# Fourteen instead of ten experts of layer 0, and 26 instead of 24 of layer 1, cast to bf16 in DRAM ahead of their use

## The chip, the cores and the metric

The kernel runs on all eight NeuronCores of one Trainium2 chip. Each core takes 2048 of the 16,384 positions (a quarter of one of two sequences) and runs the whole program on them; no core sends anything to another. The metric is the device time in microseconds of the slowest core. Lower is better.

## The reference

Two layers, each with a token mixer and then a mixture of experts. Layer 0 mixes with sliding-window attention (window 128, 16 query and 4 key heads, rotary, sinks), layer 1 with a chunked gMLP. After each mixer comes a hierarchical mixture with 32 SwiGLU experts, of which every token uses two:

```python
for i in range(DEPTH):
    h = x * (1 + sc_m) + sh_m
    y = sliding_window_sink_attention(h, ...) if i % 2 == 0 else chunked_spatial_gating(h, ...)
    x = layer_norm(DEEPNORM_ALPHA * x + (1 + gt_m) * y, ...)
    h = x * (1 + sc_f) + sh_f
    y = hierarchical_moe(h, ..., moe_w_gate_up[i], moe_w_down[i])
    x = layer_norm(DEEPNORM_ALPHA * x + (1 + gt_f) * y, ...)
```

The weights of one expert are 1024 x 512 (gate and up) and 256 x 1024 (down), given in f32 and used in bf16.

## The kernel before, in words

The program is one list of instructions per engine, written as Python generators: `pe_program`, `act_program`, `dve_program`, `pool_program`, `sp_program`. Semaphores carry all order between engines. Four stages follow each other; the times are those of the profiled core.

**Attention, up to about 548 us.** 16 tiles of 128 positions. In tile `t` the adaLN weights `adaP` are also loaded, 512 KB of bf16 at a time, two per tile, by POOL (`rest`, L1969) into two buffers, each after PE has used the one before it. SP stores the normalised tile in DRAM (`xh`, L2169). From three of the seven adaLN groups SP also stores a row of 1024 values in 4-byte pieces (`mod`, L2162), in tile 3, tile 13 and tile 15.

**Experts of layer 0, about 548 to 925 us** (`experts`, L930 for PE, L2042 for POOL, L2238 for SP). For each of 32 experts in turn POOL gathers its rows from `xh` by index (L2045), PE transposes them, computes gate, up (L958) and down (L972), DVE scales the result, and POOL scatters the rows to `ys` (L2055). The weights lie in `W`, four slots of 1.5 MB; `wslot` says which. Expert `e + 3` is loaded when PE is through with expert `e - 1`. There are two ways to load one:

- `load_expert` of POOL (L1979): from `moe_w`, f32 in DRAM (3 MB), turned into bf16 (1.5 MB) on the way. POOL's DMAs all go through queue 0.
- `load_expert` of SP (L2188): from `wb`, an internal DRAM tensor that holds bf16 already. SP's DMAs go through queue 1.

Which way is taken is in the lists `CAST[0]` and `CAST[1]`. For each expert in such a list, POOL has issued `cast(l, ex)` in an earlier stage (L1974): one DMA from `moe_w` to `wb` that reads 3 MB and writes 1.5 MB. A cast waits only for the cast eight places before it. PE's wait before L958 is for the one semaphore or the other.

**gMLP of layer 1, about 925 to 1510 us.** Steps `i` from -13 to 78; four steps are a tile (`t, cb = divmod(i, 4)`). PE multiplies by `win`, the spatial weights and `wo2` (12 MB of bf16 in all, cast on load by POOL at L2085 and L2107 at the start of the stage). SP loads `xd` and two rows of `ys` per tile and stores `xd` and `xh`.

**Experts of layer 1, about 1510 to 1825 us**, like those of layer 0; the experts 0 to 5 are preloaded in six places. Then a tail of adding and normalising to 1917 us.

**Where the casts stand in POOL's program.** In the attention loop `for t in range(NT + 4)`, one cast per `t` from `t = 2`, between the two `rest` loads of the tile; at `t = 15` it stands before the loads of experts 0 and 1, and experts 2 and 3 follow after the last tile. In the gMLP loop one cast at each step `i` from 4 on with `i % 5` 0 or 2, so at 5, 7, 10, 12 and so on; the 24th is at step 62.

```python
casts = iter(CAST[0])
for t in range(NT + 4):
    ...
    if t >= 2:
        n = next(jobs, None)
        if n is not None:
            rest(n + 2)
        ex = next(casts, None)
        if ex is not None:
            cast(0, ex)
```

Of the kernel before, what the change touches and what calls it, by code (L numbers as in the profile page):

```python
# [22 lines left out]
NE = 32  # L23
# [5 lines left out]
GROUP_END = {t0 + n - 1: g for g, (t0, n) in enumerate(GROUPS)}  # L29
EARLY = [(j, nb) for j in (1, 0, 2, 4, 3) for nb in range(4)]  # L30
REST = [(l, j, nb) for l, j in ((0, 5), (1, 1), (1, 0), (1, 4), (1, 3), (1, 2), (1, 5)) for nb in range(4)]
CAST = [[ex for ex in range(4, NE) if ex % 3 == 2] + [31], [ex for ex in range(NE) if ex % 4 != 3]]
MOD_ROW = {(0, 5): 3, (1, 2): 0, (1, 5): 1}


# [64 lines left out]
def make(told, kept):  # L100
# [45 lines left out]
    with es:  # L146
# [219 lines left out]
        def rows_of(d):  # L366
            return d.rearrange("c p n -> p c n")
# [276 lines left out]
        def pe_program(pe):  # L644
# [285 lines left out]
            def experts(l, hook):  # L930
# [14 lines left out]
                def gate_up(e, up):  # L945
# [5 lines left out]
                    if up == 0:  # L951
                        pe.wait_ge(*(ld_wb if e in CAST[l] else ld_w)[s].at(l, e))
                    for f in range(2):
# [978 lines left out]
        def pool_program(pool):  # L1932
# [43 lines left out]
            def load_expert(l, ex):  # L1976
                if ex not in CAST[l]:
                    s, v = wslot(l, ex)
# [32 lines left out]
            jobs = iter(range(len(REST)))  # L2011
            casts = iter(CAST[0])
            for t in range(NT + 4):
# [3 lines left out]
                if t >= 2:  # L2017
# [3 lines left out]
                    ex = next(casts, None)  # L2021
# [74 lines left out]
            experts(0, hook0)  # L2096
            casts = iter(CAST[1])
            for i in range(-13, 4 * NT + 15):
                t, cb = divmod(i, 4)
                if i == -12:  # L2100
                    for c in range(1, 4):
                        load_win(c)
                    pool.wait_ge(*pe_dn.at(0, LAST, 1, 1))
                    for c in range(4):
                        load_win(4 + c)
                        turn = wide("wout", c)
                        pool(pool.queue.dma_start(out=wo2[c], in_=rows_of(woutP_d[c]))).then_inc(*turn)  # L2107
                if i >= 4 and i % 5 in (0, 2):
                    ex = next(casts, None)
                    if ex is not None:  # L2110
                        cast(1, ex)
                if cb == 2 and 0 <= t - 1 < NT:
                    tile_rsqrt(1, t - 1)
                if cb == 3 and 0 <= t + 1 < NT:
                    rsqrt("v", t + 1, rstdg[:, (t + 1) % 2:(t + 1) % 2 + 1], mvg[:, (t + 1) % 2, 1:2])
                if cb == 3 and 0 <= t + 3 < NT:
                    tile_rsqrt("g", t + 3)
# [352 lines left out]
```

## Time and profile before

| | before |
|---|---|
| median of three runs | 1912.41 us (1907.94 to 1940.55) |
| the profiled execution | 1918.26 us |
| its span, slowest core (core 3) | 1917.2 us |
| spans of the eight cores | 1890.9 to 1917.2 us |
| PE, DVE, ACT, POOL busy | 66%, 65%, 34%, 25% of the span |
| queue 0 (POOL's), queue 1 (SP's) | 63.7% and 25.9% of 16 engines' span |
| casts `wb<-moe_w` | 34 |
| loads `sb_W<-moe_w` and from `wb` | 30 and 34 |

The span runs from the first to the last instruction of the slowest core. The sixteen DMA engines of a core serve both queues; a DMA share of 1 in a window means that the packets that started in it took all 16 engines' time. MB and GB/s count bytes as written, so a load from f32 into bf16 counts 1.573 MB although it reads twice that. A wait is put down to what released it.

### The profile page before, as it was taken

To read this page: it belongs to the slowest core of one execution; us is meant where nothing else is said; L and a number is where in the kernel's file an instruction comes from. 1 tells how busy PE (TensorE), PEld (TensorE's weight loads), DVE (VectorE), ACT (ScalarE), POOL (GpSimd) and SP (SyncE) were. 2 spreads that over 40 slices of the span, in tenths; PEclk is the share of its full clock that TensorE was granted. 3 is DMA by queue.
4 is the path that set the end of the run, shared out by engine and by line. 5 is a ranking of instruction groups with operands and counts; after the bars stand their busy time and mean duration, and the time that the engine had idled before them with its cause. 6 is when DMAs were issued, how large, how long until landed. Compare 5 with 4: busy or idle time off the path is not lost.

```text
span 1917.2 us, 26416 instructions; the slowest of 8 cores (1890.9 to 1917.2 us)
## 1 busy us (share of the span) xinstructions
PE 1264.6 (66%) x9719; PEld 771.0 (40%) x9719; DVE 1250.7 (65%) x2718; ACT 646.6 (34%) x1255; POOL 482.1 (25%) x579
## 2 busy tenths in 40 slices
PE   1578786778536466367258998888986286678700
PEld 1244443444234344245124544444443264556500
DVE  3366485767756556365367777777767675568579
ACT  1345453544322122122033544435443232223233
POOL 2141010100134334343201110111101253346245
PEclk9889888899768788678679999999998597889855
DMA  9989997755869999999997999999987879889995
GB/s 160 190 149 157 96 131 99 114 89 56 89 134 231 237 226 236 230 216 236 208 205 141 154 168 148 167 159 156 164 121 120 262 179 296 284 254 270 260 326 206
DMA packets 112586, 350.95 MB, mean 183 GB/s; under 512 B 31010, under 2 KB 31010, under 8 KB 107957
## 3 DMA queue, kind: packets, MB, share of 16 engines
q0 software_dynamic: 72160, 194.72, 63.7%
q1 hardware_dynamic: 40282, 154.36, 25.9%
q8 instruction: 84, 1.38, 0.3%
q14 instruction: 60, 0.49, 0.1%
HBM read 442.92 MB, written 154.15 MB: 311 GB/s over the span
## 4 chain that ended last, share of the span: by engine, by line
DMA 34%; DVE 29%; PE 26%; issue 5%; ACT 2%; POOL 2%; another core or an unknown queue 1%; DVEq 0%; SPq 0%; POOLq 0%; ACTq 0%
DMA sb_W<-moe_w 16%; PE bank L958 6%; PE bank L698 4%; DMA ys<-sb_hT,sb_slots 3%; PE bank L1061 3%; DMA sb_A<-adaP 3%; DMA sb_W<-attn_w_qkvP 3%; DMA sb_fmb<-post_ln_bT 2%; PE bank L972 2%; DVE sb_x L1918 2%; PE bank L1013 2%; DVE sb_hT L1879 2%; DMA sb_x<-gmlp_w_inP 2%; PE bank L1024 2%; DMA xh<-sb_hT 2%
## 5 line engine op out<-in xcount | busy, mean ns | idle before, releaser
L958 PE MATMUL bank<-sb_hT,sb_W 128*128 128x256 bf16 x1984 | 277.9, 301 | 164.5 <-DMA sb_W<-moe_w 159.3
L958 PEld LDWEIGHTS bank<-sb_hT,sb_W 128*128 128x128 bf16 x1984 | 207.8, 108 | 207.0 <-issue 166.6
L1733 DVE TENSOR_SCALAR sb_hT<-bank,sb_H 128x256 bf16<-128x256 f32 x256 | 126.7, 536 | 182.4 <-PE bank L940 175.8
L1247 ACT ACTIVATE sb_hT<-bank,sb_H 128x256 bf16<-128x256 f32 x256 | 130.4, 562 | 237.7 <-PE bank L940 224.0
L1943 POOL TENSOR_TENSOR sb_rstdt<-sb_mvt,sb_eps_t 128x1 f32<-128x1 f32 x48 | 8.9, 185 | 490.0 <-DVE sb_mvt L1464 489.9
L1061 PE MATMUL bank<-sb_W,sb_Z 128*128 128x512 bf16 x512 | 130.9, 402 | 0.0
L1013 PE MATMUL bank<-sb_x,sb_Z 128*128 128x512 bf16 x512 | 124.9, 388 | 6.4 <-DVE sb_cact_rep L1831 3.7
L1257 ACT ACTIVATE sb_R<-bank 128x512 f32<-128x512 f32 x64 | 38.2, 597 | 269.0 <-PE bank L958 250.6
L1024 PE MATMUL bank<-sb_x,sb_Z 128*128 128x512 bf16 x512 | 122.7, 383 | 6.9 <-DMA sb_x<-gmlp_w_inP 6.9
L972 PE MATMUL bank<-sb_W,sb_R 128*128 128x512 bf16 x496 | 120.1, 384 | 0.1
L2045 POOL DMA_INDIRECT sb_hT<-xh,sb_slots x64 | 69.2, 1081 | 191.8 <-PE bank L940 115.2
L2055 POOL DMA_INDIRECT ys<-sb_hT,sb_slots x88 | 93.5, 1062 | 92.0 <-DVE sb_hT L1753 76.1
L698 PE MATMUL bank<-sb_W,sb_hT 128*128 128x512 bf16 x384 | 116.4, 458 | 0.0
L1753 DVE TENSOR_TENSOR sb_hT<-bank,sb_gtbf 128x512 f32<-128x512 f32 x176 | 109.1, 681 | 7.0 <-DMA ys<-sb_hT,sb_slots 6.1
L1823 DVE BATCH_NORM_STATS2 sb_Z<-sb_hT 128x6 f32<-128x512 f32 x64 | 44.4, 694 | 75.7 <-ACT sb_hT L1274 72.7
L1176 ACT ACTIVATE sb_xnb<-sb_hT,sb_nmr,sb_rstdt 128x1024 bf16<-128x1024 f32 x24 | 29.8, 1240 | 185.7 <-DVE sb_nmr L1468 185.7
L1741 DVE TENSOR_TENSOR sb_R<-sb_R,bank 128x512 bf16<-128x512 f32 x64 | 43.8, 685 | 64.0 <-PE bank L958 37.2
L1403 DVE TENSOR_TENSOR sb_tA<-sb_qk,sb_cosT 128x640 f32<-128x640 f32 (+1 forms) x34 | 30.0, 883 | 79.5 <-PE bank L744 56.0
L1024 PEld LDWEIGHTS bank<-sb_x,sb_Z 128*128 128x128 bf16 x512 | 50.1, 99 | 69.0 <-DMA sb_x<-gmlp_w_inP 8.8
L940 PE MATMUL bank<-sb_ident,sb_hT 128*128 128x128 bf16 x512 | 47.4, 238 | 43.5 <-DMA sb_hT<-xh,sb_slots 29.9
L1013 PEld LDWEIGHTS bank<-sb_x,sb_Z 128*128 128x128 bf16 x512 | 49.4, 100 | 64.2 <-issue 8.4
L1148 ACT ACTIVATE sb_W<-bank 128x512 bf16<-128x512 f32 x128 | 70.8, 618 | 4.5 <-PE bank L744 4.5
(283 smaller groups left out, 2755.6 us busy)
## 6 DMA issues: line engine op xcount, KB each, us to landing
wb<-moe_w POOLq DMA_DIRECT2D x34, 1536.0 KB, 27.0
sb_W<-wb SPq DMA_DIRECT2D x32, 1536.0 KB, 14.9
sb_W<-moe_w POOLq DMA_DIRECT2D x30, 1536.0 KB
sb_W<-ys SPq DMA_DIRECT2D x64, 512.0 KB, 9.9
sb_A<-adaP POOLq DMA_DIRECT2D x30, 512.0 KB, 11.6
sb_x<-xin SPq DMA_DIRECT2D x16, 512.0 KB, 10.7
xd<-sb_x SPq DMA_DIRECT2D x16, 512.0 KB
sb_x<-gmlp_w_inP POOLq DMA_DIRECT2D x8, 1024.0 KB, 35.7
```

What stands on the lines that cost most here:

```text
L698: pe(pe.queue.matmul(banks[nb][:], hsrc[:, k, :], Wqkv[:, k, nb * 512:(nb + 1) * 512], start=(k == 0), stop=False))
L958: ins = pe(pe.queue.matmul(banks[b][:, f * 256:(f + 1) * 256], wgu[:, k, fc:fc + 128], hTe[i][:, k, :], start=(k == 0), stop=(k == 7)))
L972: ins = pe(pe.queue.matmul(banks[b][:], actx[e % 2][:, c, j * 128:(j + 1) * 128], wdn[:, c, nb * 512:(nb + 1) * 512], start=(c == 0), stop ...
L1013: pe(pe.queue.matmul(banks[b][:], hTg[t % 3][:, k, :], win[cb][:, k, :], start=(k == 0), stop=False))
L1024: pe(pe.queue.matmul(banks[b][:], hTg[t % 3][:, k, :], win[4 + cb][:, k, :], start=(k == 0), stop=False))
L1061: ins = pe(pe.queue.matmul(banks[OB[nb]][:], gatedT[i % 2][:, j, :], wo2[cb][:, j, nb * 512:(nb + 1) * 512], start=(cb == 0 and j == 0), s ...
L1148: act(act.queue.activation(out=PT[g % 2][:, blk, :], in_=banks[4 + blk][:], func=AF.Exp, scale=0.125)).then_inc(*act_at.next("PT", t, g, blk))
L1247: ins = act(act.queue.activation(out=hTe[e % 2][:, k, :], in_=banks[0][:, k2 * 256:(k2 + 1) * 256], func=AF.Identity, scale=H1[haff][:, k: ...
L1733: ins = dve(dve.queue.tensor_scalar(out=hTe[e % 2][:, k, :], in0=banks[1][:, k2 * 256:(k2 + 1) * 256], scalar1=H1[haff_i][:, k:k + 1], sca ...
L1753: dve(dve.queue.tensor_tensor(out=y[:, j, nb * 512:(nb + 1) * 512], in0=banks[4 + 2 * j + nb][:], in1=gtbf[:, nb * 512:(nb + 1) * 512], op ...
L2045: pool(pool.queue.indirect_dma_start(out=hrow[e % 4][:, j, :], out_offset=None, in_=xh_d, in_offset=bass.IndirectOffsetOnAxis(ap=slots[:, ...
L2055: pool(pool.queue.indirect_dma_start(out=ys_d, out_offset=bass.IndirectOffsetOnAxis(ap=slots[:, 2 * e + j:2 * e + j + 1], axis=0), in_=ysb ...
```

## The change

`CAST[0]` goes from the ten experts 5, 8, 11, 14, 17, 20, 23, 26, 29, 31 to the fourteen odd ones 5, 7, 9 ... 31. `CAST[1]` goes from the 24 experts with `ex % 4 != 3` to the 26 with `ex % 5 != 3`; those still loaded from f32 are 3, 8, 13, 18, 23 and 28. In the gMLP loop the first place for a cast is now step 0 and the second step 2, ahead of step 5. Nothing else is touched: the loops of POOL, SP and PE read the same lists.

```diff
--- before.py
+++ after.py
@@ -29,7 +29,7 @@
 GROUP_END = {t0 + n - 1: g for g, (t0, n) in enumerate(GROUPS)}
 EARLY = [(j, nb) for j in (1, 0, 2, 4, 3) for nb in range(4)]
 REST = [(l, j, nb) for l, j in ((0, 5), (1, 1), (1, 0), (1, 4), (1, 3), (1, 2), (1, 5)) for nb in range(4)]
-CAST = [[ex for ex in range(4, NE) if ex % 3 == 2] + [31], [ex for ex in range(NE) if ex % 4 != 3]]
+CAST = [[ex for ex in range(5, NE) if ex % 2 == 1], [ex for ex in range(NE) if ex % 5 != 3]]
 MOD_ROW = {(0, 5): 3, (1, 2): 0, (1, 5): 1}
 
 
@@ -2105,7 +2105,7 @@
                         load_win(4 + c)
                         turn = wide("wout", c)
                         pool(pool.queue.dma_start(out=wo2[c], in_=rows_of(woutP_d[c]))).then_inc(*turn)
-                if i >= 4 and i % 5 in (0, 2):
+                if i >= 0 and i % 5 in (0, 2):
                     ex = next(casts, None)
                     if ex is not None:
                         cast(1, ex)
```

## Rows read from the trace of the kernel before

**Rows 1.** The page: DMA share by slice, chain that ended last, bytes in HBM.
```profile
DMA  9989997755869999999997999999987879889995
...
HBM read 442.92 MB, written 154.15 MB: 311 GB/s over the span
...
DMA sb_W<-moe_w 16%; PE bank L958 6%; PE bank L698 4%; DMA ys<-sb_hT,sb_slots 3%; PE bank L1061 3%; DMA sb_A<-adaP 3%; DMA sb_W<-attn_w_qkvP 3%; DMA sb_fmb<-post_ln_bT 2%; PE bank L972 2%; DVE sb_x L1918 2%; PE bank L1013 2%; DVE sb_hT L1879 2%; DMA sb_x<-gmlp_w_inP 2%; PE bank L1024 2%; DMA xh<-sb_hT 2%
```

**Rows 2.** Windows, expert stages: PE, PEld, DVE, ACT, POOL busy; PEclk, DMA share, GB/s.
```profile
600.00:910.00 310.00, 183.24 (x1416) 133.78 (x1413) 177.57 (x276) 64.32 (x127) 120.28 (x116) 0.79 1.01 230
1600.00:1800.00 200.00, 151.52 (x1228) 112.07 (x1226) 141.62 (x226) 54.91 (x108) 92.42 (x88) 0.86 0.94 274
```

**Rows 3.** Waits of PE for weights, 600 to 910 and 1520 to 1815 us.
```profile
PE bank L958 <- DMA sb_W<-moe_w: 104.9, 13, 14.4
...
PE bank L958 <- DMA sb_W<-moe_w: 45.5, 5, 14.9
```

**Rows 4.** Windows at the start of the gMLP stage.
```profile
1015.00:1030.00 15.00, 15.00 (x68) 7.19 (x67) 12.36 (x13) 2.99 (x5) 1.10 (x2) 0.81 0.31 60
1030.00:1060.00 30.00, 28.51 (x164) 14.46 (x162) 23.23 (x41) 11.72 (x23) 6.22 (x11) 1.00 0.88 157
1060.00:1300.00 240.00, 216.73 (x1290) 110.44 (x1288) 180.44 (x392) 107.10 (x211) 27.56 (x59) 0.98 0.99 161
```

**Rows 5.** Windows at the end of the attention stage.
```profile
412.00:458.00 46.00, 38.70 (x384) 22.61 (x383) 30.80 (x88) 21.35 (x42) 2.99 (x7) 0.95 0.32 50
458.00:513.00 55.00, 40.95 (x374) 23.54 (x372) 41.46 (x151) 22.45 (x44) 4.97 (x11) 0.85 0.83 85
```

**Rows 6.** DMA queues and issues: 600 to 910, then 1600 to 1800 us.
```profile
q0 software_dynamic: 18098, 46.49, 75.5%
...
sb_W<-moe_w POOLq DMA_DIRECT2D x16, 1536.0 KB
...
q1 hardware_dynamic: 3837, 30.31, 45.2%
...
sb_W<-wb SPq DMA_DIRECT2D x15, 1536.0 KB
...
sb_x<-xd SPq DMA_DIRECT2D x10, 512.0 KB, 15.0
```

**Rows 7.** Timeline of PE, layer 0's experts: start, length, instructions, wait before.
```profile
672.05 3.57 PE L958 MATMUL bank<-sb_hT,sb_W 128*128 128x256 bf16 x16 [12.07 <-DMA sb_W<-moe_w]
...
708.65 3.57 PE L958 MATMUL bank<-sb_hT,sb_W 128*128 128x256 bf16 x16 [14.02 <-DMA sb_W<-moe_w]
```

**Rows 8.** DMA queue 0, 1100 to 1300 us: packets, MB, share of 16 engines.
```profile
q0 software_dynamic: 4133, 16.21, 70.1%
```

**Rows 9.** Timeline of POOL in the attention: one such instruction per tile.
```profile
328.93 0.18 POOL L1943 TENSOR_TENSOR sb_rstdt<-sb_mvt,sb_eps_t 128x1 f32<-128x1 f32 x1 [9.18 <-DVE sb_mvt L1464]
...
353.68 0.18 POOL L1943 TENSOR_TENSOR sb_rstdt<-sb_mvt,sb_eps_t 128x1 f32<-128x1 f32 x1 [9.18 <-DVE sb_mvt L1464]
...
434.53 0.18 POOL L1943 TENSOR_TENSOR sb_rstdt<-sb_mvt,sb_eps_t 128x1 f32<-128x1 f32 x1 [7.91 <-DVE sb_mvt L1464]
...
458.10 0.18 POOL L1943 TENSOR_TENSOR sb_rstdt<-sb_mvt,sb_eps_t 128x1 f32<-128x1 f32 x1 [7.91 <-DVE sb_mvt L1464]
```

**Rows 10.** Line 2162, `mod<-sb_adfm`: the store of 180.7, then that of 495.0 us.
```profile
DMA to landing us min/median/max: 54.9/54.9/54.9
...
DMA to landing us min/median/max: 30.4/30.4/30.4
```

**Rows 11.** Timeline of POOL at 483.68 us, then the chain that ended last.
```profile
483.68 1.56 POOL L1979 DMA_DIRECT2D sb_W<-moe_w  x2
...
515.22 32.20 DMA xh<-sb_hT
...
560.96 1.07 PE bank L958 x5
```

**Rows 12.** Timeline of POOL at the start of the gMLP stage.
```profile
1025.06 0.19 POOL L1943 TENSOR_TENSOR sb_Z<-sb_Z,sb_eps_t 128x1 f32<-128x1 f32 x1 [33.42 <-DVE sb_Z L1857]
```

## The prediction

> **What bounds the kernel now.** I read the page first: the 16 DMA engines are at 9 tenths in most slices, and the largest share of the chain that ended last is the load of expert weights from their f32 form, `sb_W<-moe_w`, 16% [rows 1]. Then the windows, stretch by stretch: the expert stage of layer 0 runs at a DMA share of 1.01, that of layer 1 at 0.94, with PE busy for 183 of 310 and 152 of 200 us [rows 2]. In the waits of PE, 104.9 us in layer 0 (13 times) and 45.5 us in layer 1 (5 times) are for `sb_W<-moe_w`, and not one of the longer waits is for an expert that was cast (`wb`) [rows 3]. So both expert stages are bound by weight loads. The stages that carry the casts are nearly as full: the gMLP stage is at 0.99 from 1060 to 1300 us [rows 4]. Two gaps stand out: 0.32 from 412 to 458 us, behind the tenth cast of layer 0 [rows 5], and 0.31 from 1015 to 1030 us, ahead of the first cast of layer 1 [rows 4]. The change fills exactly these gaps, and then goes beyond them.
>
> **What is moved.** Six more experts (four in layer 0, two in layer 1) are read as bf16 from `wb` by SP instead of as f32 from `moe_w` by POOL; for each, one cast from DRAM to DRAM is added earlier. In layer 0 one cast goes out per attention tile from tile 2, so the four new ones go out at tiles 12 to 15. In layer 1 the two new ones go out at steps 0 and 2, and the 24 later places stay as they are, each with another expert in it. Both lists run out in time (18 places for 14, 32 for 26), so the change does what it says.
>
> **What one swap gives in an expert stage.** In the 310 us of layer 0 queue 0 took 75.5% = 234 us and carried 16 loads from `moe_w` beside all gathers and scatters: a load is 234 / 16 = 14.6 us of all engines at the very most. In the 200 us of layer 1 queue 1 took 45.2% = 90.4 us for 15 loads of `wb` and ten of `xd`, a third as large: 90.4 / 18.3 = 4.9 us for a `wb` load [rows 6]. A swap so gives at most 14.6 - 4.9 = 9.7 us. The lower end goes by bytes read, which are twice those of `wb`: 9.8 against 4.9, a gain of 4.9 us. Between them stands what PE waits per load: 104.9 / 16 = 6.6 us in layer 0 [rows 3, 6]. There the pattern is two loads from `moe_w` to one from `wb`, with a wait of 12.07 or 14.02 us once in 36.6 us [rows 7]; it becomes one to one. I take 6 us, near the row of the waits and a little under it since the swapped load still moves its bf16 bytes: 4 x 6 = 24 us (bounds 20 and 39). In layer 1 the five waits are 9.1 us each [rows 3]; the engines leave only 6% there, so two loads fewer can't give all of it. I take 7 us, between 4.9 and 9.1: 2 x 7 = 14 us (bounds 10 and 18). Gains: 38 us. PE's own work stays far below the stage's length in both [rows 2], so no compute takes over.
>
> **What one cast costs.** From 1100 to 1300 us the only transfers on queue 0 are casts: 70.1% of 200 us = 140 us for 16.21 MB, 10.3 casts of 1.573 MB, so 13.6 us of all 16 engines each [rows 8]. A swap costs 13.6 and gives 6: it pays only where engines are idle.
>
> **Layer 0, the four casts.** Idle engine time is 0.68 x 46 = 31 us from 412 to 458 and 0.17 x 55 = 9 us from 458 to 513 [rows 5]: 40 us against 54 us of casts. A tile with a cast and nothing else in the way lasts 24.75 us (328.93 to 353.68), one without 23.57 us (434.53 to 458.10) [rows 9]: 1.2 us each, 5 us for four. The loads of `adaP` that share the queue are issued two jobs, that is one tile, ahead; that tile is what hides them, and if a load were to take longer than it, PE's next job would be late by the rest. The strided store `mod<-sb_adfm` isn't so well hidden: with casts around it landed after 54.9 us, at the end of the attention after 30.4 us [rows 10]. One goes out in tile 13 and now meets casts. I add 3 us: 8 us in the attention. The cast of tile 15 is issued just ahead of the loads of experts 0 and 1 (483.68 us) on the same queue, experts 2 and 3 and the first row gathers follow, and PE starts on the first expert at 560.96 us [rows 11]. All stand behind one more cast, so this start moves by up to 13.6 us. A part overlaps the 32.20 us for which the last store of `xh` is waited for [rows 11], since that store is on queue 1. I take 10 us. Together 18 us; bounds 5 + 3 = 8 and 8 + 24 = 32 (24.5 us is what lies between the two `mod` stores).
>
> **Layer 1, the two casts.** POOL has issued everything for the steps below 0 at 991.6 us and then idles for 33.42 us until 1025.06 [rows 12]. Both new casts are issued there back to back, behind the weights of the gMLP on queue 0; the cast of step 5 comes only after 1025.06. POOL waits for nothing new: the guard is for the cast eight back. They cost 27 us of engine time; idle are 0.69 x 15 = 10.3 us and 0.12 x 30 = 3.6 us [rows 4]. The other 13 us are pushed into a stretch at 0.99. PE is busy there for 217 of 240 us [rows 4], so part of the backlog is late without anyone waiting: I take 9 us, bounds 3 and 22. The transfers that become late first are the next `xd` and `ys` loads of SP, and then DVE waits for them, and PE for DVE.
>
> The page HBM Reference of the Trainium skill (section Specifications) speaks against this change: two cores share a stack, and with both streaming each has about 358 GB/s. By its figure a cast (4.72 MB read and written) is an estimated 13.2 us, and a load from `moe_w` (3.15 MB) 8.8 us against 4.4, so a swap gives 4.4 us and takes 13.2; with the 27 us of costs above the sum would be 27 - 26 = +1 us. The trace's 13.6 us for a cast agrees; the waits in its expert stages are larger than this rule's difference.
>
> **The sum.** -24 - 14 + 18 + 9 = -11 us. The profiled execution took 1918.26 us, 1.1 us more than its span and 5.9 us more than the median of 1912.41; I take the difference over to the median: 1912.4 - 11 = 1901 us.
>
> **Rivals.**
> (a) Slower: queue 0 at the start of layer 0's experts. The cast of tile 15 and the `mod` store that it slows act one after the other: the last `xh` store, behind `mod` on SP's queue, lands 24 us late, and the gathers come after it. For it: 54.9 us with casts around [rows 10], and the 32.20 us that already end the stage [rows 11]. Against: queue 0 is busy there before the change too. The added side becomes 8 + 30 + 9 = 47 us against 38: +9, 1921 us. It decides from the point where the added side passes 38 us.
> (b) Faster by more: every load from `moe_w` is a wait of its own, by its latency. Swaps give 4 x 7.5 + 2 x 8.5 = 47, and the gaps take the casts at 8 + 3 plus 4 us: -32, 1880 us. For it: single waits of 12 and 14 us [rows 7]. Against: the share of 1.01 [rows 2].
> (c) No difference: the swaps give only bytes, 20 + 10 = 30, and the casts cost 27: -3, 1909 us.
> (d) Bytes in HBM decide everywhere. A swap adds 3.15 MB, six add 18.9 MB; at the 311 GB/s of the page's HBM line [rows 1] that is 61 us: 1973 us. Against: the two gaps [rows 4, 5]. It is the rule of HBM Reference in the Trainium skill, carried to the whole span.
>
> **How the numbers follow.** Forecast 0.50, (a) 0.17, (b) 0.17, (c) 0.13, (d) 0.03. With all gains high and all costs low the sum is -57 + 11 = -46 us, the other way -30 + 54 = +24 us. The range of 1880 to 1930 us leaves out (d), the far half of (b), and the upper tail of (a). Over 2% faster (38 us, about what a measurement of this kernel can tell from no change) needs more than (b) at its centre: 0.06. Over 2% slower is (d) and a tail of (a): 0.04. Within 2%: 0.90.
>
> **What would show it.** The share from 412 to 458 us rises from 0.32 to about 0.9; tiles 12 to 15 last about 25 us; the first expert matmul comes 12 to 22 us later; from there to the end of layer 0's experts it is 24 us shorter, with PE's wait for `sb_W<-moe_w` near 80 us. The first gMLP tiles last some 3 us longer each; layer 1's waits come four times and sum to some 32 us. I am wrong if the expert stage of layer 0 shrinks by less than 15 us, if its start doesn't move, or if the gMLP stage grows by over 20 us.

## The result and the profile after

The changed kernel takes 1.0163 times the time of the kernel before, 95% interval 1.0120 to 1.0206 (medians 1946.15 and 1919.99 us of four runs each). The ratio is of fast runs alone (the chip has a second, slower state, and the 1940.55 us of the kernel before is more than 1.5% above its fastest run), so it isn't the quotient of these medians. The forecast was 11 us faster, 1901 us; it is about 31 us slower (0.0163 x 1912). The profiled execution took 1936.22 us against 1918.26. The measured time lies above the forecast range of 1880 to 1930 us.

The page of the changed kernel, the same three lines as in [rows 1]:

```profile
DMA  9989997669987999998999999998976969999895
...
HBM read 452.36 MB, written 163.59 MB: 318 GB/s over the span
...
DMA sb_W<-moe_w 13%; PE bank L958 7%; DMA xd<-sb_hT 7%; DMA sb_A<-adaP 4%; PE bank L698 4%; DMA ys<-sb_hT,sb_slots 3%; PE bank L1061 3%; DMA xh<-sb_hT 3%; PE bank L972 2%; DMA sb_W<-attn_w_qkvP 2%; DMA sb_fmb<-post_ln_bT 2%; DVE sb_x L1918 2%; DMA sb_x<-gmlp_w_inP 2%; PE bank L1013 2%; PE bank L940 2%
```

The two gaps are gone (the share is 0.91 from 412 to 458 us and 1.04 from 1015 to 1033), and 18.9 MB more go through HBM. In the chain, the weights have fallen from 16% to 13%, and the stores `xd<-sb_hT`, which weren't among its named parts before, stand there with 7%.

Where the time went is read best stage by stage. The table is worked out from the traces of all eight cores: in each, the first and last matmul of lines 958 and 972 (experts) and of lines 1013 and 1061 (gMLP) bound the stages; each figure is the median over the cores, in us. Between profiles of kernels in which a stage is unchanged it differs by up to 9 us for the start (546.7 to 555.8) and for experts 1 (280.7 to 289.8), by 7 for experts 0 and by 4 for the gMLP (see the table of all runs below).

| | start of layer 0's experts | experts 0 | to gMLP | gMLP | to experts 1 | experts 1 | tail |
|---|---|---|---|---|---|---|---|
| before | 552.4 | 361.9 | 45.1 | 505.4 | 50.8 | 285.3 | 102.0 |
| changed | 576.0 | 347.3 | 44.5 | 524.1 | 50.5 | 272.8 | 102.8 |
| difference | +23.6 | -14.6 | -0.6 | +18.7 | -0.3 | -12.5 | +0.8 |
| forecast | +18 | -24 | | +9 | | -14 | |

The stages add up to +15 us; the profiled executions differ by 18 and the timed medians by more, so this table places half to most of the loss and shows its parts, not the last microsecond.

The windows of the changed kernel on its slowest core, 6 (length; PE, PEld, DVE, ACT, POOL busy; PEclk, DMA share, GB/s), beside [rows 2, 4, 5]:

```profile
412.00:458.00 46.00, 38.72 (x384) 22.50 (x382) 29.91 (x83) 20.55 (x42) 4.57 (x10) 0.95 0.91 117
458.00:513.00 55.00, 39.93 (x369) 23.13 (x367) 40.94 (x147) 21.71 (x44) 5.15 (x11) 0.86 1.02 104
513.00:565.00 52.00, 3.44 (x29) 1.84 (x29) 24.08 (x132) 4.45 (x8) 2.02 (x3) 0.51 1.02 137
600.00:910.00 310.00, 190.94 (x1431) 139.13 (x1431) 182.61 (x281) 64.55 (x128) 115.66 (x115) 0.79 0.97 239
1060.00:1300.00 240.00, 210.30 (x1212) 106.80 (x1210) 170.34 (x350) 98.44 (x192) 30.32 (x61) 0.94 1.00 157
1620.00:1820.00 200.00, 149.96 (x1241) 112.45 (x1242) 138.59 (x222) 55.50 (x110) 91.62 (x85) 0.87 0.95 291
```

From 412 to 458 us the share is 0.91 where it was 0.32, as forecast. From 458 to 565 us it is 1.02 throughout. The expert stage of layer 0 has gone from 1.01 to 0.97: the engines have less to do there, but part of what was freed is idle. That is the first sign of why it shrank by 15 and not by 24 us.

**The start of layer 0's experts.** The chain that ended last, core 6:

```profile
503.92 48.94 DMA xh<-sb_hT
...
552.89 17.42 another core or an unknown queue
...
572.69 2.44 DMA sb_hT<-xh,sb_slots
...
579.72 3.28 PE bank L958 x16
```

In [rows 11] the chain waits 32.20 us for the last store of `xh`, issued at 515.22 us. Here it goes through the store before that one (48.94 us) and a piece without a known cause (17.42 us), in which the last store lands. The landing of the last store itself, issued at 516.9 us:

```profile
DMA to landing us min/median/max: 53.5/53.5/53.5
```

So like against like, it takes 53.5 us instead of 32.2. POOL's timeline shows what stands around it:

```profile
483.88 0.73 POOL L1974 DMA_DIRECT2D wb<-moe_w  x1
484.54 1.60 POOL L1979 DMA_DIRECT2D sb_W<-moe_w  x2
...
513.45 1.57 POOL L1979 DMA_DIRECT2D sb_W<-moe_w  x2
571.27 1.12 POOL L2045 DMA_INDIRECT sb_hT<-xh,sb_slots  x1 [56.24 <-DMA xh<-sb_hT]
```

The cast of tile 15 goes out at 483.88 us, the loads of experts 0 and 1 right behind it, those of 2 and 3 at 513.45. Then POOL is idle for 56.24 us, released by the last `xh` store. On SP's queue this store stands behind `mod<-sb_adfm` and two broadcast loads. `mod` landed 30.4 us after its issue in [rows 10]; changed:

```profile
DMA to landing us min/median/max: 52.9/52.9/52.9
```

This is rival (a), with its row: 52.9 us, near the 54.9 us of tile 3.

**The gMLP.** POOL issued both new casts at once. Their issue, and how long after it they landed:

```profile
998.70 1.56 POOL L1974 DMA_DIRECT2D wb<-moe_w  x2
```

```profile
DMA to landing us min/median/max: 48.2/57.9/67.6
```

They went out as forecast, but landed only 48 and 68 us later. What they slow are SP's transfers of `x`. One `xd` store goes out per tile, so the steps between them are the tiles. SP's timeline before, and then changed:

```profile
1071.09 0.32 SPq L2174 DMA_DIRECT2D xd<-sb_hT  x1
...
1098.09 0.32 SPq L2174 DMA_DIRECT2D xd<-sb_hT  x1
...
1125.11 0.32 SPq L2174 DMA_DIRECT2D xd<-sb_hT  x1
...
1156.10 0.32 SPq L2174 DMA_DIRECT2D xd<-sb_hT  x1
```

```profile
1086.31 0.32 SPq L2174 DMA_DIRECT2D xd<-sb_hT  x1
...
1113.00 0.32 SPq L2174 DMA_DIRECT2D xd<-sb_hT  x1
...
1145.56 0.64 SPq L2174 DMA_DIRECT2D xd<-sb_hT  x1
...
1178.92 0.57 SPq L2174 DMA_DIRECT2D xd<-sb_hT  x1
```

Both views start at the second of the sixteen stores. Before, tiles last 27.0 us until 1125.11, and the first one of 31.0 us comes after that. Changed, the second step shown lasts 32.6 us and the third 33.4. The slow pace begins one to two tiles earlier; at the end of the stage the tiles are the same in both. In the median over the cores, 5 of the 19 us lie ahead of the first `xd` store and 13 in the eight tiles behind it. The store itself shows why the pace is slower. The chain that ended last, before and then changed:

```profile
1098.09 23.26 DMA xd<-sb_hT
```

```profile
1113.00 30.77 DMA xd<-sb_hT
...
1145.56 31.76 DMA xd<-sb_hT
```

SP's program loads `x` for a later tile only when this store has landed: the loads behind the two stores of the changed kernel go out 0.1 us after their landings (1143.89 and 1177.43 us).

**Waits for weights.** PE's waits in the two expert stages, against 104.9 (13) and 45.5 us (5) in [rows 3]:

```profile
PE bank L958 <- DMA sb_W<-moe_w: 98.2, 13, 12.2
...
PE bank L958 <- DMA sb_W<-moe_w: 46.5, 5, 21.0
```

Fourteen loads instead of eighteen follow the first four in layer 0. The cores differ in these counts (11 to 13 waits changed, 13 to 16 before). In the median over the cores and over the whole stage, PE waited 113 us in 14.5 waits before and 96 us in 11.5 changed: fewer waits, each not shorter (7.8 and 8.3 us). In layer 1 it is 55 us in 7 waits and 46 us in 5.

### The profile page after: what moved, and what is told of

Same layout as the page of the kernel before. It is cut to its first block, busy times and chain, and to the rows that moved or that the text cites. A ratio compares the mean times of both kernels' runs of the same rounds, so it can differ in the third digit from the quotient of the medians.

```text
span 1935.1 us, 26422 instructions; the slowest of 8 cores (1893.5 to 1935.1 us)
## 1 busy us (share of the span) xinstructions
PE 1268.8 (66%) x9719; PEld 773.9 (40%) x9719; DVE 1249.8 (65%) x2718; ACT 645.6 (33%) x1255; POOL 476.8 (25%) x579
## 4 chain that ended last, share of the span: by engine, by line
DMA 39%; PE 26%; DVE 25%; issue 4%; ACT 2%; another core or an unknown queue 2%; POOL 1%; SPq 1%; DVEq 0%; POOLq 0%; ACTq 0%
DMA sb_W<-moe_w 13%; PE bank L958 7%; DMA xd<-sb_hT 7%; DMA sb_A<-adaP 4%; PE bank L698 4%; DMA ys<-sb_hT,sb_slots 3%; PE bank L1061 3%; DMA xh<-sb_hT 3%; PE bank L972 2%; DMA sb_W<-attn_w_qkvP 2%; DMA sb_fmb<-post_ln_bT 2%; DVE sb_x L1918 2%; DMA sb_x<-gmlp_w_inP 2%; PE bank L1013 2%; PE bank L940 2%
## 5 line engine op out<-in xcount | busy, mean ns | idle before, releaser
L958 PE MATMUL bank<-sb_hT,sb_W 128*128 128x256 bf16 x1984 | 273.1, 298 | 144.7 <-DMA sb_W<-moe_w 144.7
L1061 PE MATMUL bank<-sb_W,sb_Z 128*128 128x512 bf16 x512 | 137.5, 417 | 0.0
L940 PE MATMUL bank<-sb_ident,sb_hT 128*128 128x128 bf16 x512 | 47.3, 236 | 60.0 <-DMA sb_hT<-xh,sb_slots 47.0
L1403 DVE TENSOR_TENSOR sb_tA<-sb_qk,sb_cosT 128x640 f32<-128x640 f32 (+1 forms) x34 | 30.0, 882 | 80.4 <-PE bank L744 56.5
L1013 PEld LDWEIGHTS bank<-sb_x,sb_Z 128*128 128x128 bf16 x512 | 49.7, 100 | 63.3 <-issue 10.1
L1061 PEld LDWEIGHTS bank<-sb_W,sb_Z 128*128 128x128 bf16 x512 | 51.6, 106 | 55.5 <-issue 17.8
## 6 DMA issues: line engine op xcount, KB each, us to landing
sb_W<-wb SPq DMA_DIRECT2D x38, 1536.0 KB, 13.4
sb_W<-ys SPq DMA_DIRECT2D x64, 512.0 KB, 10.7
```

The source lines that it names most:

```text
L940: ins = pe(pe.queue.matmul(banks[b2][:, k2 * 256 + j * 128:k2 * 256 + (j + 1) * 128], hrow[e % 4][:, j, k * 128:(k + 1) * 128], ident[:], ...
L958: ins = pe(pe.queue.matmul(banks[b][:, f * 256:(f + 1) * 256], wgu[:, k, fc:fc + 128], hTe[i][:, k, :], start=(k == 0), stop=(k == 7)))
L1013: pe(pe.queue.matmul(banks[b][:], hTg[t % 3][:, k, :], win[cb][:, k, :], start=(k == 0), stop=False))
L1061: ins = pe(pe.queue.matmul(banks[OB[nb]][:], gatedT[i % 2][:, j, :], wo2[cb][:, j, nb * 512:(nb + 1) * 512], start=(cb == 0 and j == 0), s ...
```

## The experiments

Each ratio is to the kernel before, run beside it on the same chip, with its 95% interval. The kernel before had a median of 1911 us beside e1 to e3 and m1, and of 1929 to 1930 us beside the others. The stage times are compared with its one profile, of 1918.26 us, so their sums can differ from a ratio by some 10 us. In this table are the stage times of every run, worked out as above:

| run | ratio | start | experts 0 | gMLP | to experts 1 | experts 1 |
|---|---|---|---|---|---|---|
| e1_l0_only | 1.0090 (1.0064 to 1.0117) | 568.5 | 348.0 | 506.9 | 51.4 | 280.7 |
| e2_l1_only | 1.0065 (1.0038 to 1.0093) | 546.7 | 360.1 | 522.6 | 50.2 | 274.9 |
| e3_l1_late | 1.0121 (1.0098 to 1.0143) | 546.9 | 355.1 | 503.5 | 80.4 | 278.5 |
| m1_after_latemod | 1.0121 (1.0083 to 1.0158) | 568.6 | 345.3 | 523.7 | 49.7 | 273.5 |
| n1_gain_only | 0.9876 (0.9814 to 0.9938) | 555.8 | 349.9 | 508.4 | 50.6 | 278.4 |
| n2_cost_only | 1.0225 (1.0178 to 1.0273) | 577.9 | 362.0 | 526.3 | 49.7 | 282.0 |
| c1_two_at_12_13 | 1.0030 (1.0003 to 1.0056) | 582.2 | 347.1 | 507.4 | 49.0 | 284.0 |
| e4_24_early | 1.0122 (1.0078 to 1.0166) | 553.4 | 360.7 | 528.5 | 47.2 | 284.7 |
| k1_gaps | 1.0050 (1.0017 to 1.0082) | 558.5 | 353.7 | 509.8 | 74.1 | 277.9 |
| k2_gaps_latemod | 1.0036 (1.0008 to 1.0064) | 562.7 | 352.1 | 507.5 | 71.5 | 275.2 |
| m3_rows_before_2_3 | 1.0034 (1.0006 to 1.0062) | 563.7 | 357.9 | 509.2 | 53.9 | 289.3 |
| p1_pairs | 0.9975 (0.9945 to 1.0006) | 554.2 | 361.4 | 506.8 | 48.6 | 283.7 |
| k3_12_and_24 | 0.9943 (0.9909 to 0.9978) | 558.2 | 352.7 | 508.3 | 52.7 | 289.8 |
| k4_12_and_22 | 0.9954 (0.9914 to 0.9995) | 554.1 | 354.0 | 506.1 | 53.5 | 297.7 |
| k5_10_and_22 | 1.0036 (1.0003 to 1.0068) | 554.3 | 360.8 | 505.4 | 51.4 | 297.5 |

### The two parts alone

```diff
e1:
-CAST = [[ex for ex in range(4, NE) if ex % 3 == 2] + [31], [ex for ex in range(NE) if ex % 4 != 3]]
+CAST = [[ex for ex in range(5, NE) if ex % 2 == 1], [ex for ex in range(NE) if ex % 4 != 3]]
e2:
+CAST = [[ex for ex in range(4, NE) if ex % 3 == 2] + [31], [ex for ex in range(NE) if ex % 5 != 3]]
-                if i >= 4 and i % 5 in (0, 2):
+                if i >= 0 and i % 5 in (0, 2):
```

> Layer 0's part alone: fourteen casts in the attention, layer 1 as before. Theory A (the late mod store on SP's queue is paced by a queue 0 that never empties, and the last xh store behind it is what ends the attention): tiles 12 to 14 keep their length, the mod store of tile 15 lands after about 53 us instead of 30, the first expert matmul comes about 24 us later (median over the cores), and the expert stage of layer 0 is about 15 us shorter; gMLP and layer 1's experts unchanged within 3 us; the whole about +9 us. Rival B (the two parts disturb one another, or the loss is in the gMLP stage alone): start less than 12 us later, whole at or below the kernel before.

> Layer 1's part alone: 26 casts from step 0, layer 0 as before. Theory A (each added cast takes its full 13.6 us in a stage whose DMA engines are full): gMLP about 18 us longer, layer 1's experts about 13 us shorter, whole about +5 us, layer 0 unchanged within 3 us. Rival B (the gMLP was slowed because layer 0's part had shifted the cores against each other): gMLP less than 8 us longer, whole about 6 us faster than before.

Each part alone loses, 0.9% and 0.65%, and together they make the 1.6%. Rival B is out in both runs. Theory A had every sign, but the whole loses more than it said (17 and 12 us against 9 and 5). Layer 0's part moves the start by 16 us (forecast in this run's expectation: 24) and shortens the experts by 14. Layer 1's part lengthens the gMLP by 17 us and shortens its experts by 10. Neither disturbs the other.

### Gain and cost by themselves

```diff
n1 (lists of the change; casts as before; SP reads a copy that exists):
-            casts = iter(CAST[0])
+            casts = iter(CAST[0][:10])
-            casts = iter(CAST[1])
+            casts = iter(CAST[1][:24])
+                    c = ex if ex in CAST[l][:(10, 24)[l]] else CAST[l][0]
n2 (lists of before; six casts more, read by nobody):
-            casts = iter(CAST[0])
+            casts = iter(CAST[0] + [4, 6, 7, 9])
-            casts = iter(CAST[1])
+            casts = iter([3, 7] + CAST[1])
```

> The load lists of the change (14 and 26 experts from wb), but only the ten and 24 casts of the kernel before, at their old places: experts 25, 27, 29 and 31 of layer 0 take the bf16 weights of expert 5, experts 30 and 31 of layer 1 those of expert 0, so their own casts are left out. Theory A (a swap saves little because the expert stages are held by what all DMAs together have to move, of which a load from wb still takes its share): layer 0's experts 10 to 16 us shorter than before, layer 1's 9 to 14 us, everything else within 4 us of before; whole about 22 to 28 us faster. Rival B (the gain of a swap was as forecast, 24 and 14 us, and the later start or the other casts took part of it back inside the stages): layer 0's experts over 20 us shorter, whole over 34 us faster.

> The load lists of the kernel before, but 14 and 26 casts at the places of the change; the six added ones (experts 4, 6, 7, 9 of layer 0, 3 and 7 of layer 1) write copies that nothing reads. Theory A: first expert matmul 18 to 24 us later than before, gMLP 15 to 19 us longer, experts of both layers within 4 us of before; whole 33 to 43 us slower. Rival B (what costs is the changed reading order of the lists, not the casts): start and gMLP within 6 us of before.

In n1 six experts read another expert's weights, so its output is not the right one; it measures time alone. The swaps without their casts give 1.24% (0.6 to 1.9), 24 us. The two expert stages show 19 of these, 12 us in layer 0 and 7 in layer 1, and all stages together 13, as the profiles differ by 12 us (1906.10 against 1918.26). The casts without the swaps cost 2.25%, 43 us: the start 25.5 us later and the gMLP 20.9 us longer. The difference, about +1.0%, has the sign of the change and, within the intervals, its size. The forecast had 38 gained against 27 spent. Rival B of each run is out.

### What holds the start of layer 0's experts

```diff
m1 (SP's program, on top of the change; with the `late` argument in `rest`, not shown):
                 if t == NT - 1:
-                    sp.wait_ge(*pe_ada.at("r", len(REST) - 1))
-                    load_aset(0)
                 if t == NT:
...
                     bc_load(gtbf[:], mod_d[3:4, :], ld_gt, "f", 0)
+                    sp.wait_ge(*pe_ada.at("r", len(REST) - 1))
+                    load_aset(0)
+                    rest(len(REST) - 1, late=True)
```

> The changed kernel, with SP's last mod store and the two broadcast loads of post_ln moved behind the last xh store. Theory A (the mod store on queue 1 is what delays the last xh store and with it the start of the experts): the last xh store lands by 545 us, the first expert matmul comes 18 to 28 us earlier than in the changed kernel, whole about 20 us faster than the changed kernel. Rival D (queue 0: the row gathers queue behind the loads of experts 2 and 3, which land at about 571 us in any case): xh lands early, but the first expert matmul moves by less than 6 us and the whole doesn't gain.

The move does what it should: in the median over the cores the last `xh` store lands at 520.9 us instead of 563.7, and the first row gathers are issued at 538.4 us instead of 564.6. But PE's first transpose of gathered rows starts at 564.3 us against 564.1 in e1 and 571.4 in the changed kernel. Layer 0's part alone on core 5, first gather of POOL and first transposes of PE (L940):

```profile
554.50 1.13 POOL L2045 DMA_INDIRECT sb_hT<-xh,sb_slots  x1 [47.45 <-DMA xh<-sb_hT]
```

```profile
L940 PE MATMUL bank<-sb_ident,sb_hT x32: 219/312/314, 558.4 to 566.0; 128*128 128x128 bf16 x32
```

and with the store moved, the same core:

```profile
532.25 1.12 POOL L2045 DMA_INDIRECT sb_hT<-xh,sb_slots  x1 [26.95 <-DVE sb_wsel L1541]
```

```profile
L940 PE MATMUL bank<-sb_ident,sb_hT x32: 264/314/314, 557.1 to 565.6; 128*128 128x128 bf16 x32
```

The gather is issued 22 us earlier, is no longer released by `xh` but by DVE, and PE starts 1.3 us earlier: 4 us behind the issue in the first case, 25 in the second. What it waits for stands in queue 0: on all eight cores of m1, PE's first transpose comes 1.3 to 4.0 us after the load of expert 3 has landed, which was issued ahead of the gathers. So there are two limits at nearly the same time, SP's store and queue 0, and queue 0 alone keeps the start where it is. That the store alone would do so too wasn't run. Rival D, queue 0, is what m1 shows, though the start moved by 7.4 us against the changed kernel, where D said less than 6; e1 and the changed kernel, alike in layer 0, also differ by 7.5. That `mod` too is slowed is shown by 52.9 us, but taking it and the two broadcast loads away doesn't free the stage.

```diff
m3 (layer 0's part, late mod store, and in POOL's program):
-            load_expert(0, 2)
-            load_expert(0, 3)
...
                 for e in range(3):
                     fetch(e)
+                if l == 0:
+                    load_expert(0, 2)
+                    load_expert(0, 3)
```

> Layer 0's part with the late mod store, and POOL issues the loads of experts 2 and 3 behind the first six row gathers instead of ahead of them. Theory D (the gathers stand in queue 0 behind those two loads): first expert matmul 12 to 20 us earlier than with layer 0's part alone (568 us in the median), at 550 to 556; experts 2 and 3 are late in turn, so the expert stage is 10 to 20 us longer and the whole hardly moves. Rival G (something else than queue 0, such as the slot table of DVE, sets the start): start within 4 us of 568 us.

With the gathers ahead of those two loads, PE's first transpose comes at 556.7 us in the median, 7.4 us ahead of e1, though the slot table of DVE was ready 11 us later than in e1 (544.5 against 533.1). From table to transpose it is 12.2 us instead of 31 (e1) and 27 (m1, 536.9 to 564.3). The first expert matmul moved by 4.8 us only, below the 12 to 20 expected, and experts 2 and 3 are late in turn (the stage is 10 us longer than in e1). But m3's attention ended later, and 7 of these us were there before the first added cast went out. Counted from the last tile of the attention (POOL's last instruction of line 1943), the first expert matmul comes after these times, medians over the cores:

| before | changed | e1 | n2 | m1 | m3 | c1 | k3 |
|---|---|---|---|---|---|---|---|
| 45.3 | 63.5 | 62.0 | 66.9 | 59.6 | 46.4 | 45.6 | 44.9 |

The runs with layer 0 as before lie between 42 and 46 us. So the added casts cost 17 to 22 us here, moving the store gives back 2 to 4, and moving the gathers ahead of the loads as well gives back another 13: 15.6 us between e1 and m3, inside what theory D said. (The ratios of m3 and e1 differ by more than their stages do; this stays open.)

```diff
c1 (layer 0's part, four casts at two tiles):
-                    ex = next(casts, None)
-                    if ex is not None:
-                        cast(0, ex)
+                    for _ in range(2 if t in (12, 13) else 1):
+                        ex = next(casts, None)
+                        if ex is not None:
+                            cast(0, ex)
```

> Layer 0's part alone, but its last four casts go out two at tile 12 and two at tile 13, none at 14 and 15; layer 1 as before. Theory D (queue 0 is what delays the start: loads of experts 0 to 3 and the row gathers stand behind the cast of tile 15): the start comes 10 to 16 us earlier than with one cast each in tiles 12 to 15, at about 555 us, the experts stay 12 to 14 us shorter, whole 3 to 10 us below the kernel before. Rival E (the engines' total work before the start counts, wherever the casts stand; what the gap cannot take is pushed on): start within 5 us of that with one cast each, about 565 us or later, whole still slower than before.

Both theories missed here. The start is at 582.2 us, later still, but by the table above not for the reason of either: with no cast at tiles 14 and 15, the way from the last tile to the first expert matmul is 45.6 us, as before. The delay arises inside the attention. Waits of PE, 430 to 520 us, core 5:

```profile
PE bank L665 <- DMA sb_A<-adaP: 27.7, 2, 23.9
```

The `adaP` loads are behind two casts in queue 0, PE waits 23.9 us for one of them, and the tile behind the second pair, tile 14, lasts 48 us instead of 25. The cover that the prediction named for these loads, one tile, is just used up by one cast and gone with two. (By its stages this run is some 14 us longer than the profile of the kernel before, by its ratio 6; its profiled execution, 1933.22 us, is near its median of 1935.02, and it is the kernel before that took 1928.62 us beside it and 1918.26 in its profile.)

### Early and late casts in the gMLP

```diff
e3: lists of e2, with
                 if i >= 4 and i % 5 in (0, 2):
e4: lists of before, with
-                if i >= 4 and i % 5 in (0, 2):
+                if i >= 0 and i % 5 in (0, 2):
```

> 26 casts in layer 1, but from step 4 as before, so that the last two go out at steps 65 and 67; layer 0 as before. Theory A (what counts is how many casts the full stage carries, and a cast at the end only pushes what follows): gMLP 0 to 8 us longer, but the way from its last matmul to the first expert matmul 10 to 20 us longer, experts about 13 us shorter; whole within 6 us of the kernel with layer 1's part alone. Rival C (what hurts is the backlog that the two early casts build up and that then stands for the whole stage, slowing every store and load of x): gMLP unchanged within 3 us, whole 5 us or more below the kernel with layer 1's part alone.

> The lists of the kernel before; only the 24 casts of layer 1 start at step 0 instead of 5 and so end at step 57 instead of 62. Theory A (total work of the engines): gMLP within 5 us of before, since what is added at the start is missing at the end, whole within 5 us. Rival C (a backlog of two casts, once built up, stands through the stage and slows every tile): gMLP 12 to 18 us longer, as with 26 casts from step 0, whole 8 us or more slower.

Late, the two casts leave the gMLP alone (503.5 us) but make the way to the experts 30 us longer, where theory A said 10 to 20, and the whole is 0.6% slower than e2, against both theories. Early, 24 casts cost the gMLP as much as 26: 528.5 us. So the total of the stage isn't what counts, against theory A. SP's stores of `xd` in e4:

```profile
1086.32 0.32 SPq L2174 DMA_DIRECT2D xd<-sb_hT  x1
...
1113.32 0.40 SPq L2174 DMA_DIRECT2D xd<-sb_hT  x1
...
1145.50 0.62 SPq L2174 DMA_DIRECT2D xd<-sb_hT  x1
...
1179.72 0.68 SPq L2174 DMA_DIRECT2D xd<-sb_hT  x1
```

The slow steps, 32.2 and 34.2 us, stand where the changed kernel has its 32.6 and 33.4, one to two tiles earlier than before. Rival C named this, and the 23 us measured are above its 12 to 18. And the steps saved at the end, 58 to 62, give back only 3.6 us on the way to the experts. A cast costs by where it stands.

### Why a swap gives only half

```diff
p1 (ten casts; the other four experts take expert 6's bf16 weights; layer 1 as before):
+CAST = [[ex for ex in range(4, NE) if ex % 4 > 1], [ex for ex in range(NE) if ex % 4 != 3]]
+                    c = ex if l or ex in CAST[0][:10] else CAST[0][0]
```

> Fourteen experts of layer 0 from wb, with only ten casts as before (experts 26, 27, 30 and 31 take the bf16 weights of expert 6), but in pairs: 4 and 5 from f32, 6 and 7 from wb, and so on; layer 1 as before. With every second expert the stage was 12 us shorter, while the engines' work had fallen by about 22 us and their share from 1.01 to 0.97. Theory H (with a single f32 load ahead the engines run dry, two in flight keep them full): share back at 1.00 or more, layer 0's experts 18 to 23 us shorter than before. Rival I (the order doesn't matter, the rest is lost in the few steps at the ends of the stage): 10 to 14 us shorter, as with every second one.

From the DMA packets of layer 0's experts (35 us behind the first to 10 us ahead of the last expert matmul, median over the cores), a load from `moe_w` took 10.7 us of the engines and one from `wb` 5.1, so four swaps free 22 us. The stage shrank by 12 in n1, and its share fell from 1.01 to 0.97. (p1, like n1, reads weights of another expert in four places and gives no right output.) In pairs the stage didn't shrink at all (361.4 us), at a share of 0.93: both theories fall. PE's waits in p1, core 5:

```profile
660.19 3.57 PE L958 MATMUL bank<-sb_hT,sb_W 128*128 128x256 bf16 x16 [9.70 <-DMA sb_W<-moe_w]
...
685.02 3.57 PE L958 MATMUL bank<-sb_hT,sb_W 128*128 128x256 bf16 x16 [3.08 <-DMA sb_W<-moe_w]
...
709.22 3.57 PE L958 MATMUL bank<-sb_hT,sb_W 128*128 128x256 bf16 x16 [15.06 <-DMA sb_W<-moe_w]
...
734.88 3.18 PE L958 MATMUL bank<-sb_hT,sb_W 128*128 128x256 bf16 x16 [2.86 <-DMA sb_W<-moe_w]
```

With four slots, a load goes out only when PE frees one, and two f32 loads in a row have to share the time of two experts. PE then waits 9.7 and 15.06 us for one and 3 us for the other, and in the two bf16 experts behind them, which are ready, the engines run dry. Every second expert spreads the f32 loads best of the orders tried. That slots are what empties the engines is argued from these waits and shares; a run with more slots wasn't made.

### Where a cast is free

```diff
k1:
+CAST = [[5, 8, 10, 12, 15, 17, 19, 22, 24, 26, 29, 31], [ex for ex in range(NE) if ex % 5 != 3]]
+                if i >= 4 and (i % 5 in (0, 2) or i in (53, 58)):
k2: k1 with the move of m1
k3: twelve as in k1, layer 1 as before
k4: twelve; layer 1 with
+    [ex for ex in range(NE) if ex % 3 or ex == 0]
+                if i >= 9 and i % 5 in (0, 2):
k5: k4 with the ten of before
```

> Two of layer 0's four added casts (tiles 12 and 13, so twelve in all) and both of layer 1's, but these at steps 53 and 58, where the engines idle, in place of 0 and 2. Theory A (a cast costs nothing where the engines idle and its full time where they don't; those of tiles 14 and 15 delay the start of layer 0's experts, those of steps 0 and 2 slow the first eight gMLP tiles): start of the experts within 5 us of before, layer 0's experts 4 to 8 us shorter, gMLP plus the way to layer 1's experts 3 to 9 us longer, its experts 7 to 12 us shorter; whole 5 to 12 us below the kernel before. Rival F (any added cast costs about what it saves or more, wherever it stands): whole at or above the kernel before.

> The same, and the last mod store and the two post_ln loads of SP moved behind the last xh store. Theory D (queue 0 is what the start waits for; SP's queue only where it is later still): on the cores where the last xh store landed last, the start comes up to 8 us earlier, in the median 0 to 5 us; whole 0 to 5 us below the kernel without this move. Rival A (SP's queue): start 10 us or more earlier.

> Twelve casts in layer 0 (the added two at tiles 12 and 13), layer 1 as before. Theory A (only where the engines idle is a cast free, and that was so at tiles 12 and 13 alone): start within 4 us of before, layer 0's experts 5 to 9 us shorter, rest unchanged, whole 2 to 7 us below the kernel before. Rival F (an added cast costs at least what it saves wherever it stands): whole at or above the kernel before.

> The same in layer 0, and 22 instead of 24 casts in layer 1, from step 10 on, so that the first two go away; experts 3, 6, 9 ... 30 come from f32. Theory C (the backlog that the first casts of the gMLP build up slows the tiles behind it; two casts more at the start cost 18 to 23 us): gMLP 8 to 18 us shorter than before, layer 1's experts 6 to 12 us longer; whole 3 to 12 us below the kernel before. Rival J (the price is not the same in the other direction: up to now the first tiles keep PE's pace): gMLP less than 5 us shorter, whole slower than with twelve and 24.

> Layer 0 as before (ten casts), 22 in layer 1 from step 10 on. Theory C: 0 to 8 us below the kernel before. Rival J: 3 to 10 us above it. Beside the run with twelve and 22 it says again what two casts of layer 0 at tiles 12 and 13 are worth: theory A 3 to 7 us.

k1 loses 0.5%: its experts of layer 0 are 8 us shorter, but the casts of steps 53 and 58, near engines that were partly idle before (shares 0.79 and 0.48 from 1420 to 1460 us, some 15 us of idle time for 27 us of casts), turned the way to layer 1's experts from 51 into 74 us. Landing of the casts issued from 1405 to 1460 us, k1 and then before:

```profile
DMA to landing us min/median/max: 36.9/60.6/73.9
```

```profile
DMA to landing us min/median/max: 14.2/18.3/43.5
```

The idle time was real but too short, and the casts of steps 60 and 62 and the preload of six experts stand right behind it. k2 moved nothing that can be told from k1, so neither of its theories' earlier starts is seen. k3 keeps layer 0's two casts of tiles 12 and 13 alone: 0.9943 (0.9909 to 0.9978), **faster than both kernels**, by 0.6% or some 11 us against the kernel before, where theory A said 2 to 7. That it is faster rests on its eight timed runs and not on the stages, as its profiled execution (1931.98 us) was its slowest fast one. In it the experts are 9 us shorter and the start is 5.8 us later, of which 4.9 us were there before the first added cast went out; from the last tile to the first expert matmul it takes 44.9 us, as before (45.3). k4 and k5 answer the other question: without the first two casts the gMLP is unchanged (506.1 and 505.4 us), since its first tiles last the same 27 us anyhow, and the experts of layer 1 lose 12 us. Theory C's price doesn't hold downward; rival J was right on the stage and on k5's whole (0.36%, 7 us), though k4's whole isn't slower than k3's by more than the intervals. 24 casts from step 5 stand at the edge. k4 against k5 gives 0.8%, 16 us, for the two casts at tiles 12 and 13, more than the 3 to 7 expected and than the 7 us by which the experts of layer 0 differ.

## Why the prediction was wrong

- **What bounds the kernel:** the waits for weights in both expert stages, the full DMA engines in the casts' stages and the two gaps were read rightly. Two steps behind them failed: what a swap gives, and what the casts cost where they stand. The second is the larger: 43 us measured in n2 where the forecast had 27.
- **What one swap gives.** The step that failed first is "I take 6 us, near the row of the waits". n1 shows 12 us for four in layer 0, 3 each, below the lower bound of 4.9; the change itself 14.6, under the 15 us that the prediction gave as a sign of being wrong. A swap freed 5.6 us of engine time, near that bound, and half of it stayed idle. In layer 1 "I take 7" for each is 3.5 (n1), 5 (e2) to 6 (the change; k4 and k5 lose 6 each in the other direction), with a scatter of 9 us in this stage. A stage at a share of 1.01 was taken to be bound by the engines alone; after the change it is at 0.97. That the rest of the wait is for free slots is argued, not shown.
- **What one cast takes of the engines,** 13.6 us, held (13.4 in the changed kernel from 1100 to 1300 us). What it costs in time is another matter, as the next two points show.
- **Layer 0's casts.** The attention came out cheaper than the 8 us said: tiles 12 to 14 kept their length (mean over the cores 23.8, 23.6 and 26.0 us against 23.6, 23.5 and 25.4), and the step behind them grew (22.1 against 18.1). The term that was mis-sized is "I take 10 us": from the last tile to the first expert matmul the kernel takes 17 to 22 us longer (changed, e1, n2), more than the whole "up to 13.6 us" of one cast. The reason given, that queue 0's delay overlaps with the wait for `xh`, assumed that one would hide the other; both grew together, and m1 shows that queue 0 alone suffices. Rival (a) named the place, the `mod` store and its 24 us; it too had only half of the pair, and its 38 us for layer 0 is above the 16 to 25 by which the start moved.
- **Layer 1's casts.** The mis-sized term is "I take 9 us": 17 to 21 us. The reason, that part of the backlog is late without anyone waiting, failed in place: the load of `x` for a tile waits for the store of another, and that store takes 31 us instead of 23 beside a queue 0 that no longer runs empty. Idle engine time, 14 us, was subtracted as though a cast used it up and was gone. e4 shows the same price, 23 us, with no added work at all.
- **The sum** was -24 - 14 + 18 + 9; n1 and n2 make it -24 + 43. By the rule of HBM Reference (Specifications) in the Trainium skill, as the prediction used it, the sum came out at +1 us; its estimate of 4.4 us for a swap is nearer to the 3 to 6 us measured than the 6 and 7 taken, and the runs side with the rule there. What made the loss beyond that sum is where the casts stand: e4 shows their price at the same count.
- The range reached to 1930 us and the measured time lies outside; the bounds of the swap were drawn from waits and bytes and didn't allow for idle engines.

## What to carry to other kernels

When work is moved from a full stage into gaps of another, price it by what stands behind it in its queue and by what the next stage waits for, not by idle time minus work. Test gain and cost each by itself: do the added work and leave it unread, and use a copy that exists in place of the added work. Where two waits end within a few microseconds of each other, removing one shows nothing, so look at what the released instruction waits for next. Count a stage's start from the last event before the change takes effect: m3 hid a gain of 16 us behind an attention that ran later.

## What the runs showed of the hardware

A store of 1024 pieces of 4 bytes landed after 30.4 us where queue 0 ran nearly empty on the way, after 52.9 us where it never did, and after 54.9 us among casts. The packet records show why. The queues of the changed kernel's slowest core from 509 to 539 us, while the store was under way (packets, MB, share):

```profile
q0 software_dynamic: 813, 3.20, 100.0%
q1 hardware_dynamic: 814, 0.01, 3.9%
```

One packet of queue 1, a piece of 4 bytes, goes for one packet of queue 0. The kernel before, from 515 to 519 us:

```profile
q1 hardware_dynamic: 897, 0.22, 85.2%
q0 software_dynamic: 96, 0.33, 69.9%
```

Here queue 0 had little to do, and most of the store went in 4 us. So the queues are served turn by turn: sixteen engines have 64 pieces each, and 52.9 / 64 = 0.83 us for a piece is of the order of one packet of a cast (13.6 us x 16 / 384 packets = 0.57 us). The Trainium skill, DMA: Bandwidth & Descriptors, section Queues, rings and completion order, says that an engine takes turns between its queues packet by packet, a packet typically of 9 to 17 descriptors. The trace agrees with the turns. With 9 to 17 pieces in a packet the 64 would go in 4 to 8 turns, by an estimate of 2 to 5 us (at 0.57 us each); the 52.9 us and the records, one for each piece, speak against that for this store. No run changed the size of the pieces.

A cast from DRAM to DRAM took 13.6 us of engine time and a load with the same cast into the on-chip memory 10.7 us, though the shortest packets of both took 0.32 us. That packets of the cast are held up more often is the likely reason, and isn't shown.
